# A ninth slot for the ring of expert weights, laid over dead buffers, and an expert loop of three a turn

**Profile.** How to read it: one execution, slowest core, us unless ns; L and a number is a source line. 1 busy time by engine, 2 the same in 40 slices (tenths; PEclk the granted TensorE clock), 3 DMA queues, 4 the chain that set the end, 5 groups by cost and what they waited for, 6 DMA issues and landing times.

```text
span 1595.8 us, 20357 instructions
## 1 busy us (share of the span) xinstructions
PE 1508.4 (95%) x8382; PEld 778.6 (49%) x8383; DVE 369.3 (23%) x712; ACT 285.0 (18%) x451; POOL 34.5 (2%) x86
## 2 busy tenths in 40 slices
PE   5999899999999998999999989989999999999998
PEld 3885687733333333333333333333333885888443
DVE  2475442412121211111112112112111233301003
ACT  2123312211111111111111111111111232100000
POOL 5000110000000000000000000000000000000000
PEclk9999999899999999999999999999999999999999
DMA  9865204789999999999999999999999641444420
GB/s 347 293 235 213 77 3 177 301 341 426 430 428 428 428 427 427 431 429 428 427 427 430 430 428 427 427 430 430 428 427 412 245 149 62 159 158 159 158 106 27
DMA packets 75038, 503.23 MB, mean 315 GB/s; under 512 B 5278, under 2 KB 8496, under 8 KB 50416
## 3 DMA queue, kind: packets, MB, share of 16 engines
q1 hardware_dynamic: 72240, 498.22, 76.2%
q10 hardware_dynamic: 2752, 4.34, 0.8%
HBM read 501.49 MB, written 1.05 MB: 315 GB/s over the span
## 4 chain that ended last, share of the span: by engine, by line
PE 70%; DMA 25%; DVE 3%; ACT 1%; ACTq 1%; issue 0%; SPq 0%; DVEq 0%
DMA ring<-in_w_gate_up 24%; PE psum L1105 16%; PE psum L1141 9%; PE psum L1351 6%; PE psum L1366 5%; PE psum L634 5%; PE psum L1173 3%; PE psum L1054 3%; PE psum L559 2%; PE psum L1038 2%; PE psum L972 2%; PE psum L1308 2%; PE psum L1376 2%; PE psum L1098 1%; PE psum L681 1%; PE psum L1323 1%
## 5 line engine op out<-in xcount | busy, mean ns | idle before, releaser
L1105 PE MATMUL psum<-ring,work 128*64 128x512 f32 x2048 | 457.5, 597 | 44.2 <-DMA ring<-in_w_gate_up 44.2
L1105 PEld LDWEIGHTS psum<-ring,work 128*64 128x64 f32 x2048 | 140.5, 137 | 359.8 <-issue 270.0
L1141 PE MATMUL psum<-ring,work 128*64 128x512 f32 x1024 | 226.8, 595 | 1.6
L2121 DVE TENSOR_SCALAR work<-psum 128x512 f32<-128x512 f32 x32 | 22.1, 692 | 629.0 <-PE psum L1105 629.0
L1141 PEld LDWEIGHTS psum<-ring,work 128*64 128x64 f32 x1024 | 71.3, 137 | 136.4 <-issue 130.0
L1633 ACT ACTIVATE work<-work 128x512 f32<-128x512 f32 x32 | 20.1, 629 | 445.5 <-DVE work L2121 445.5
L1351 PE MATMUL psum<-xT,ring 128*128 128x256 f32 x448 | 96.9, 379 | 0.0
L1351 PEld LDWEIGHTS psum<-xT,ring 128*128 128x128 f32 x448 | 85.0, 190 | 11.5
L1366 PE MATMUL psum<-ring 128*128 128x512 f32 x192 | 82.6, 592 | 0.0
L634 PE MATMUL psum<-hT,ring 128*128 128x256 f32 (+1 forms) x368 | 80.4, 380 | 1.1 <-DMA ring<-in_w_in 1.1
L634 PEld LDWEIGHTS psum<-hT,ring 128*128 128x128 f32 (+1 forms) x368 | 68.3, 186 | 13.3 <-ACT hT L1443 1.3
(11 more groups left out here) (432 smaller groups left out, 1259.5 us busy)
## 6 DMA issues: line engine op xcount, KB each, us to landing
ring<-in_w_gate_up SPq DMA_DIRECT2D x128, 2048.0 KB, 32.0
ring<-in_w_down SPq DMA_DIRECT2D x72, 2048.0 KB, 35.3
ring<-in_w_ada SPq DMA_DIRECT2D x12, 2048.0 KB, 12.8
ring<-in_w_up SPq DMA_DIRECT2D x8, 2048.0 KB, 7.6
ring<-in_w_in SPq DMA_DIRECT2D x6, 2048.0 KB, 8.6
ring<-in_w_out SPq DMA_DIRECT2D x4, 2048.0 KB, 7.7
ring<-in_w_in_sb SPq DMA_DIRECT2D x4, 2048.0 KB, 22.8
ring<-in_w_mem_kv SPq DMA_DIRECT2D x1, 2048.0 KB, 9.1
```

The costliest lines, as they stand in the source:

```text
L1105: ins = mm(B(1 + u)[CAP * h:CAP * (h + 1), :], xe[:, k % 4, k // 4, :], w[:, k % 2, c0:c0 + 512], start=False, stop=k == KT - 1)
L1141: last = mm(B(3)[CAP * h:CAP * (h + 1), :], act[:, k % 4, k // 4, :], w[:, k % 4, 512 * h:512 * (h + 1)], start=k == 0, stop=k == KT - 1)
```

**Timings so far.**

| | before |
|---|---|
| time, median of 3 | 1598.03 us (1597.63 to 1599.55) |
| profiled execution | 1597.56 us, span 1595.8 us |
| TensorE busy | 1508.4 us, 95% |
| gate and up matmuls (L1105) | x2048, 457.5 us, idle before them 44.2 us, released by the DMA of the ring |
| down matmuls (L1141) | x1024, 226.8 us, idle before them 1.6 us |
| DMA | 503.23 MB, mean 315 GB/s |
| chain that ended last | PE 70%, DMA 25%; DMA into the ring from w_gate_up 24% |

**Reference program.**

```python
def hybrid_layer(x, c, ...):
    mods = jax.nn.silu(c) @ w_ada + b_ada
    shift1, scale1, gate1, shift2, scale2, gate2 = jnp.split(mods[:, None, :], 6, axis=-1)
    h = rms_norm(x, norm1_g) * (1.0 + scale1) + shift1
    proj = h @ w_in
    ...
    x = x + gate1 * (jnp.concatenate([y_rwkv, y_moba], axis=-1) @ w_out)
    h = rms_norm(x, norm2_g) * (1.0 + scale2) + shift2
    y = moe_ffn(h.reshape(B * S, D), w_router, b_router, w_gate_up, b_gate_up, w_down, b_down)
    return x + gate2 * y.reshape(B, S, D).astype(x.dtype)

    def expert_block(args):                      # in moe_ffn, for the tokens of expert e
        tok, e = args
        xb = h[tok]
        gu = xb @ w_gate_up[e] + b_gate_up[e]    # 1024 x 2048
        gate = jnp.minimum(gu[:, :D_FF], SWIGLU_LIMIT)
        up = jnp.clip(gu[:, D_FF:], -SWIGLU_LIMIT, SWIGLU_LIMIT)
        act = (up + 1.0) * gate * jax.nn.sigmoid(SWIGLU_ALPHA * gate)
        return act @ w_down[e] + b_down[e]       # 1024 x 1024
```

**Patch.** The ring has nine slots instead of eight. The ninth, `ring[:, 8, :]`, lies over `hT` and four of the five modulation accumulators, which had tiles of their own; the last readers of these are the logits and the fifth `mod_sum`, and the sync engine waits for both before it loads a piece there. The pieces take the slots in the order of `FILL`. The second layer takes its weights through slots 7, 0, 1, 8, and its tiles (`ws2`) move from slots 0 to 3 to slots 3 to 6. Nine slots and six pieces an expert repeat after three experts, so the loops of TensorE and of the sync engine take three experts a turn. Ten turns make 30 experts; the last two follow outside of TensorE's loop, with the same body written out for each.

```diff
--- before.py
+++ after.py
@@ -37,10 +37,12 @@
 ATT_SCALE = HD ** -0.5
 ALPHA = 2.0 ** 0.25
 CAP = 64
-RING = 8
+RING = 9
 PRO_RING = 4
+FILL = [4, 5, 6, 7, 0, 1, 8, 2, 3]
+POST_SLOTS = [7, 0, 1, 8]
 SLOT = 4096
-UNROLL = 4
+UNROLL = 3
 CHUNKS_E = 6
 N_MOE = E_N * CHUNKS_E
 TOP_K = 4
@@ -176,7 +178,7 @@
         item_e = sb("item_e", [1, N_ITEM], I32)
         item_p = sb("item_p", [1, N_ITEM], I32)
         xT = sb("xT", [P, KT, T])
-        hT = sb("hT", [P, KT, T])
+        hT = ring[:, 8, 0:KT * T].rearrange("p (k t) -> p k t", k=KT)
         tok = sb("tok", [P, TT, D])
         yT = sb("yT", [P, KT, T])
         work = sb("work", [P, 6560])
@@ -185,7 +187,7 @@
         def B(i):
             return psum[:, i, :]
 
-        ws = ring[:, PRO_RING:RING, :].rearrange("p a b -> p (a b)")
+        ws = ring[:, 4:8, :].rearrange("p a b -> p (a b)")
 
         def view(base, off, shape):
             n = int(np.prod(shape))
@@ -251,7 +253,8 @@
         ada_sb = [view(ws, 8192 + 512 * i, [512]) for i in range(2)]
         ada_late = view(tok_f, 0, [512])
         ada_last = [view(work_f, o, [512]) for o in (3072, 4736)]
-        mod_acc = [sb(f"mod_acc{i}", [P, 512])[:, :] for i in range(5)]
+        mod_acc = ([ring[:, 8, KT * T + 512 * i:KT * T + 512 * (i + 1)] for i in range(4)]
+                   + [sb("mod_acc4", [P, 512])[:, :]])
         x2sq = view(work_f, 1024, [KT, T])
         shift_d = view(work_f, 5384, [KT, P])
 
@@ -276,7 +279,7 @@
         memT = view(tok_f, 0, [KT, T])
 
 
-        ws2 = ring[:, 0:PRO_RING, :].rearrange("p a b -> p (a b)")
+        ws2 = ring[:, 3:7, :].rearrange("p a b -> p (a b)")
         sbq = view(ws2, 0, [6, T])
         sbk = view(ws2, 1536, [6, T])
         sbv = view(ws2, 3072, [TT, SB_W])
@@ -326,17 +329,20 @@
             return ring[:, s, 0:KT * n].rearrange("p (k n) -> p k n", k=KT)
 
         def moe_slot(m):
-            return (m + PRO_RING) % RING
+            return FILL[m % RING]
 
         W_SB = [[(2304, T), (0, T)], [(768, 512)], [(256, 512)], [(1280, 512)], [(1792, 512)]]
         N_POST = len(W_SB) + 2 + 8 + 8
 
+        def moe_loads(s):
+            return sum(moe_slot(m) == s for m in range(N_MOE))
+
         def post_slot(n):
-            return PRO_RING + n % PRO_RING
+            return POST_SLOTS[n % 4]
 
         def post_count(n):
 
-            return sum(len(W_SB[x]) if x < len(W_SB) else 1 for x in range(n % PRO_RING, n + 1, PRO_RING))
+            return sum(len(W_SB[x]) if x < len(W_SB) else 1 for x in range(n % 4, n + 1, 4))
 
         block = ctx.enter_context(nc.Block())
 
@@ -389,10 +395,13 @@
                 s, j = moe_slot(m), m % CHUNKS_E
                 return ring[:, s, :].rearrange("p (k n) -> p k n", k=2 if j < 4 else 4)
             for m in range(RING):
-                if m >= PRO_RING:
-                    pro_freed(N_PRO - PRO_RING + m - PRO_RING)
+                if m < 4:
+                    sp_.wait_ge(*at("y_ready"))
+                elif m == 6:
+                    sp_.wait_ge(*at("logits"))
+                    sp_.wait_ge(S("mod_sum"), 5)
                 else:
-                    sp_.wait_ge(*at("y_ready"))
+                    pro_freed(N_PRO - PRO_RING + [4, 5, 7, 8].index(m))
                 load(moe_dst(m), moe_src(m // CHUNKS_E, m % CHUNKS_E), S(f"moe_in{moe_slot(m)}"))
             sp_.wait_ge(*at("npass_ready"))
 
@@ -428,10 +437,10 @@
 
             for n in range(N_POST):
                 s = post_slot(n)
-                if n < 2:
-                    freed(4 + n, g_early)
+                if n < 3:
+                    freed(3 + n, g_early)
                 elif n < 4:
-                    freed(n - 2, g)
+                    freed(0, g)
                 elif n < 9:
                     sp_.wait_ge(S("lin_done"), [2, 5, 6, 8, 10][n - 4])
                 elif n < 11:
@@ -1076,72 +1085,87 @@
...
             pe.reg_mov(pg, 0)
-            with pe.Fori(0, E_N // UNROLL) as i:
+            def expert(pieces, landed, passes):
+
+                slots = [moe_slot(m) for m in pieces]
+                n = pe.value_load(passes, min_val=1, max_val=T // CAP)
+                with pe.Fori(0, n):
...
+            rounds = E_N // UNROLL
+            per_round = UNROLL * CHUNKS_E // RING
+            with pe.Fori(0, rounds) as i:
                 for j in range(UNROLL):
+                    pieces = range(CHUNKS_E * j, CHUNKS_E * (j + 1))
+
                     def landed(c):
-                        m = CHUNKS_E * j + c
-                        pe.wait_ge(S(f"moe_in{moe_slot(m)}"), i * (16 * 3) + 16 * (m // RING + 1))
...
+                        m = pieces[c]
+                        pe.wait_ge(S(f"moe_in{moe_slot(m)}"), i * (16 * per_round) + 16 * (m // RING + 1))
+
+                    expert(pieces, landed, npass[0:1, bass.ds(i * UNROLL + j, 1)])
+            for e in range(rounds * UNROLL, E_N):
+                pieces = range(CHUNKS_E * e, CHUNKS_E * (e + 1))
+
+                def landed(c):
+                    pe.wait_ge(S(f"moe_in{moe_slot(pieces[c])}"), 16 * (pieces[c] // RING + 1))
+
+                expert(pieces, landed, npass[0:1, e:e + 1])
             g = pe.snap(pg)
             pe.wait_ge(S("e_ye"), g + 1)
             pe.wait_ge(S("e_selT"), g + 1)
@@ -1149,7 +1173,7 @@
 
 
             def arrived2(n):
-                pe.wait_ge(S(f"moe_in{post_slot(n)}"), 16 * (N_MOE // RING + post_count(n)))
+                pe.wait_ge(S(f"moe_in{post_slot(n)}"), 16 * (moe_loads(post_slot(n)) + post_count(n)))
 
             def post_w(n):
                 return slot8(post_slot(n))
```

More of the change, by code:

```diff
@@ L1078, in _, with gate_up @@
             pe.reg_mov(pg, 0)
-            with pe.Fori(0, E_N // UNROLL) as i:
+            def expert(pieces, landed, passes):
+                slots = [moe_slot(m) for m in pieces]
+                n = pe.value_load(passes, min_val=1, max_val=T // CAP)
+                with pe.Fori(0, n):
+                    g = pe.snap(pg)
+                    pe.reg_add(pg, pg, 1)
+                    pe.wait_ge(S("e_one"), g + 1)
+                    pe.wait_ge(S("e_xe"), g + 1)
+                    pe.wait_ge(S("e_selT"), g + 1)
+                    for u in range(2):
+                        for h in range(2):
+                            r0 = E_N * (2 * u + h)
+                            mm(B(1 + u)[CAP * h:CAP * (h + 1), :], one_e[r0:r0 + E_N, :], bgu[r0:r0 + E_N, :],
+                               start=True, stop=False)
+                    def gate_up(k, u):
+                        w = ring[:, slots[k // 2], :].rearrange("p (k n) -> p k n", k=2)
+                        for h in range(2):
+                            c0 = FF * u + 512 * h
+                            ins = mm(B(1 + u)[CAP * h:CAP * (h + 1), :], xe[:, k % 4, k // 4, :],
+                                     w[:, k % 2, c0:c0 + 512], start=False, stop=k == KT - 1)
+                        return ins
+                    for c in range(3):
+                        landed(c)
+                        for k in (2 * c, 2 * c + 1):
+                            for u in range(2):
+                                last = gate_up(k, u)
+                        last.then_inc(S("e_gu"), 1)
+                    landed(3)
+                    for u in range(2):
+                        for k in (6, 7):
+                            last = gate_up(k, u)
+                        last.then_inc(S("e_gu"), 1)
+                    gather(g + 2)
+                    pe.wait_ge(S("e_ye"), g + 1)
+                    scatter()
+                    pe.wait_ge(S("e_act"), g + 1)
+                    for c in range(4):
+                        last = tr(B(3)[:, c * P:(c + 1) * P], act_tm[:, c * P:(c + 1) * P])
+                    last.then_inc(S("e_actturn"), 1)
+                    pe.wait_ge(S("e_selw"), g + 1)
+                    for ti in range(TT):
+                        last = tr(B(1)[:, ti * P:(ti + 1) * P], selw[:, ti, :, :].rearrange("p a b -> p (a b)"))
+                    last.then_inc(S("e_selturn"), 1)
+                    turn_x(g + 2)
+                    pe.wait_ge(S("e_actT"), g + 1)
+                    for k in range(KT):
+                        if k % 4 == 0:
+                            landed(4 + k // 4)
+                        w = ring[:, slots[4 + k // 4], :].rearrange("p (k n) -> p k n", k=4)
+                        for h in range(2):
+                            last = mm(B(3)[CAP * h:CAP * (h + 1), :], act[:, k % 4, k // 4, :],
+                                      w[:, k % 4, 512 * h:512 * (h + 1)], start=k == 0, stop=k == KT - 1)
+                        if k % 4 == 3:
+                            last.then_inc(S("e_down"), 1)
@@ L1080, in _ @@
+            rounds = E_N // UNROLL
+            per_round = UNROLL * CHUNKS_E // RING
+            with pe.Fori(0, rounds) as i:
                 for j in range(UNROLL):
+                    pieces = range(CHUNKS_E * j, CHUNKS_E * (j + 1))
                     def landed(c):
```

(3 more changed lines are left out.)

**Outcome.** Run time stayed within half a per cent, down by 0.28%.

| | before | after |
|---|---|---|
| median, 7 executions of each | 1599.90 us (1597.63 to 1604.28) | 1595.06 us (1593.58 to 1598.38) |
| ratio, 95% interval | | 0.9972 (0.9962 to 0.9983) |
| profiled execution | 1597.56 us, span 1595.8 us | 1595.94 us, span 1594.2 us |
| first gate and up matmul starts | 320.92 us | 324.73 us |
| first load behind the first slot given back is issued | 325.99 us | 329.70 us |

A forecast was written before the change was run, and what follows sets the result against it. The prediction took the expert weight stream at 428 GB/s to bound the kernel where the change acts. One piece moved into the gap ahead saves 4.9 us: 1598.0 - 4.9 = 1593.1 us, range 1591.5 to 1595.3.

The forecast's parts named there:

- What bounds the stage: Expert stage: the weight stream bounds it at 428 GB/s without a gap; bringing the last piece earlier shortens the kernel equally.
- The size of the gain: Last wait for expert weights: one piece less to move after the stream restarts, 4.9 us off.
- That the piece fits into the gap and delays nothing: Ahead of the experts: the ninth slot's 4.90 us load fits gaps of 10.6 and 2.7 us, delaying nothing an expert awaits.
- That the loads for the next layer move up by the same step and nothing waited for them: Next layer's weight loads: they come earlier by the same 4.9 us step, and nothing had waited for them.
- That the written-out experts cost nothing: Two experts behind TensorE's loop: two or three more instruction packets while the DMA is full, no visible wait.
- the base of the sum: Whole kernel: 1598.0 us taken as the time before the change, from which 4.9 us was subtracted.
- The stated way to the other side: Leaving the loop: fresh code stalls TensorE 4 us at each of two experts, no gain kept, 1601 us; slower had chance 0.04.

**Why the prediction was right in its mechanism and off in its base.**

The main cause of the measured outcome: the ninth slot lets one more piece of 2.097 MB be loaded while the DMA engines stand still ahead of the experts, and the stage behind it, which ends when the weights have come, has one piece less to wait for. With the whole change in place but that one load held until the first slot came back, the kernel took 0.9996 of the time before, against 0.9972 with it.

**What bounds the stage.** It was said that the weight stream does, at 428 GB/s without a gap, and that bringing its last piece earlier is worth its full length. That was right. The time from the restart of the stream (the first load issued after the first expert gave back a slot) to the end of the last wait for gate and up weights fell from 895.0 to 889.7 us, the rate stayed 428 GB/s, and what follows kept its 374.8 us. The Trainium skill, HBM Reference, Specifications (TRN2), says that a core streaming alone gets about 425 GB/s and is bounded by its 16 DMA engines. By that rule the stream had no rate left to win and only its idle time could pay, and the trace agrees: 428 GB/s at a DMA share of 1.01.

**The size of the gain.** 4.9 us were forecast, 2.097 MB at 428 GB/s. From restart to last wait the kernel lost 5.3 us in the profiled pair; against the 894.5 to 894.7 us that three other kernels with eight pieces loaded ahead took, it lost 4.8 to 5.0 us. Holding back one of the nine first pieces and then two, in the changed kernel, added 4.8 and then 5.0 us to that time. In whole kernel time 0.31% was forecast (4.9 of 1598.0) and 0.28% came, which is inside the interval of 0.17 to 0.38%.

**That the piece fits into the gap and delays nothing.** Right: the pause of the stream ahead of the restart shrank from 10.6 to 8.3 us of missing transfer, and the gap of 2.7 us before it closed, 5.0 us together. The ninth slot's load was issued at 306.18 us, ahead of the last two of the others (309.3 and 311.5 us), and TensorE waited for no expert weights before 560 us.

**That the loads for the next layer move up by the same step and nothing waited for them.** Right for the last of these six loads, which is issued 5.3 us earlier counted from the restart. The first is issued 14.0 us earlier (878.0 us after the restart before, 864.1 after). TensorE waited for none of them in either kernel, so this was worth nothing.

**That the written-out experts cost nothing.** Right: with four of them written out behind the loop of the kernel before it took 0.9997 of the time, and from 1090 to 1260 us TensorE waited 10.2 instead of 10.0 us for weights. Two or three packets of instructions were forecast for two written-out experts; three came. The Trainium skill, Runtime: NRT & Kernel Launch, Instruction fetch mechanics, says that the sequencer fetches its next block of 16 KiB by a DMA queue of its own while it executes. The trace agrees: with four experts written out, 5 packets with 0.08 MB came from 1080 to 1240 us, and no added wait shows.

**The step that failed** is the base of the sum, "1598.0 - 4.9 = 1593.1 us", and with it the width of the range. It took the time of the three executions before, 1597.6 to 1599.6 us, for the kernel's level. They were low draws: 30 executions of the same kernel had a median of 1600.35 us, 2.3 us more than the base, and reached from 1597.5 to 1604.7 us. The kernel after came at 1595.06 us, 2.0 us over the forecast, only 0.2 us inside of the upper bound of 1595.3, and three of its seven executions lay above that bound. 1600.35 x 0.9972 gives 1595.9 us, outside of it.

The missing term is the part ahead of the experts, whose length differs from one execution to the next. In the profiled pair the first gate and up matmul came at 320.9 us before and at 324.7 us after; in the four other kernels it came at 323.3 to 326.2 us. Behind the last wait all six profiled executions take the same 374.8 us, and between restart and last wait the four kernels with eight pieces loaded ahead agree within 0.6 us; so in these traces the differences that the pieces don't explain lie ahead of the experts. The 3.8 us of the pair are not the change's: with the new layout of the dead buffers alone, the kernel took 0.9992 of the time before (0.9982 to 1.0002).

What goes with it is the granted TensorE clock. From 335 to 1590 us it is 1.00 in all six traces. From the start to the first gate and up matmul its mean is 0.96 where that matmul comes at 320.9 and 323.3 us, 0.95 at 324.4 and 324.7 us, and 0.94 at 325.7 and 326.2 us. Windows of the kernel before, and of the kernel after (granted clock third from the right):

```profile
100.00:120.00 20.00, 20.00 (x91) 17.06 (x90) 16.60 (x19) 5.16 (x9) 0.00 (x0) 1.00 0.57 200
...
240.00:260.00 20.00, 17.84 (x202) 12.63 (x198) 4.31 (x8) 6.60 (x11) 0.00 (x0) 0.91 0.01 2
260.00:280.00 20.00, 19.28 (x91) 15.91 (x88) 6.83 (x16) 4.09 (x9) 0.00 (x0) 1.00 0.94 368
```

```profile
100.00:120.00 20.00, 20.00 (x77) 15.57 (x77) 14.47 (x16) 5.63 (x9) 0.00 (x0) 0.87 0.39 139
...
240.00:260.00 20.00, 17.84 (x214) 14.27 (x214) 4.72 (x8) 5.28 (x9) 0.00 (x0) 0.88 0.00 1
260.00:280.00 20.00, 19.27 (x85) 13.25 (x86) 6.04 (x14) 1.92 (x3) 0.00 (x0) 0.86 0.68 256
```

A granted clock below 1.00 here is a mean over time at 2.4 and at 1.2 GHz. From 100 to 120 us TensorE is busy all the time in both, and at 0.87 it gets 77 matmuls done instead of 91. Ahead of that window the kernels are level: the same multiplication on VectorE starts at 91.33 us in both. Behind it another one starts at 142.47 us before and at 145.77 us after, 3.3 us later. From 140 to 150 us the clock is 0.83 before and 1.00 after, and a ScalarE operation behind that starts at 156.76 and at 158.37 us, only 1.6 us later. Over the 30 executions of the kernel before, the ten with a mean granted clock of 0.990 or more had a median of 1598.0 us, the thirteen with 0.987 or less 1601.1 us. No run changed the clock by itself, so over whole executions this is a correlation, and why the clock falls at different places from one execution to the next stays open.

The stated way to the other side, a stall of 4 us at each written-out expert and 1601 us, did not come.

**What to carry to other kernels.**

Where a stage is bound by a stream that is already at its full rate, a further buffer pays once, with one buffer's transfer time, and only if that transfer falls into a gap of the stream ahead of the stage; look for idle DMA slices there, not at the waits inside of the stage. Buffers that are dead by then can hold it at no cost of their own. State a forecast as a difference or ratio, and take the level it is subtracted from, and the width of the range, from the spread of many executions, not from three.

**What was not expected of the hardware.**

The same program varied by 7.2 us (1597.5 to 1604.7 us in 30 executions). The expert stage repeated far better: from the first load issued after a slot came back to the end of the last wait for weights, with eight pieces loaded ahead, it took 895.0, 894.5, 894.7 and 894.6 us in four different kernels, while their first gate and up matmul ranged over 5.2 us (320.9 to 326.2). To read a change of 5 us in a kernel of 1600 us, the length of the stage between two events of the trace was the sharper measure.
